# First weight sums of the second block's projections made by two transfers instead of VectorE

## What was changed

For 77 chunks (38 in layer 2, 39 in layer 3: all chunks by seven from c_in to the gates) VectorE no longer makes `s[0]`. GpSimd starts a transfer of 256 KB from memory, quarter 2 into `s[0]`; when that has landed it starts a second one, which adds quarter 3 to it. Both follow TensorE's release of the buffer (`w_used`, when it begins the chunk before). The loop is placed at the head of GpSimd's work in the layer and begins when the layer's norm is known (`rstd_ready`). VectorE makes `s[2]`, waits for the second transfer, and makes `s[1]` and `s[3]`.

```diff
+BY_DMA = {FAST_FROM[_L, "c_in"] + _i: 0 for _L in range(DEPTH, 2 * DEPTH) for _i in range(1 + (_L == DEPTH), 40)}
+BY_DMA = {_f: _n for _n, _f in enumerate(BY_DMA)}
...
 def weights_by_dve(v, seven, ring, f):
...
-    e.tensor_tensor(s[:, 0, :], w[:, 2, :], w[:, 3, :], ALU.add).then_inc(sems.sum_by_dve, 1)
-    e.tensor_tensor(s[:, 2, :], w[:, 0, :], w[:, 2, :], ALU.subtract).then_inc(sems.sum_by_dve, 1)
-    e.wait_ge(sems.sum_by_dve, 4 * SUMMED[f] + 1)
+    if f in BY_DMA:
+        e.tensor_tensor(s[:, 2, :], w[:, 0, :], w[:, 2, :], ALU.subtract).then_inc(sems.sum_by_dve, 2)
+        e.wait_ge(sems.first_summed[f % 2], 16 * first_sums(f))
+    else:
+        e.tensor_tensor(s[:, 0, :], w[:, 2, :], w[:, 3, :], ALU.add).then_inc(sems.sum_by_dve, 1)
+        e.tensor_tensor(s[:, 2, :], w[:, 0, :], w[:, 2, :], ALU.subtract).then_inc(sems.sum_by_dve, 1)
+        e.wait_ge(sems.sum_by_dve, 4 * SUMMED[f] + 1)
     e.tensor_tensor(s[:, 1, :], s[:, 0, :], w[:, 0, :], ALU.subtract).then_inc(sems.sum_by_dve, 1)
...
+def first_sum_by_dma(g, seven, w, f):
+
+    e, sems, c = g.e, g.sems, FAST[f] - DEPTH * CHUNKS1
+    s = seven.s[:, f % 2, 0, :]
+    e.wait_ge(sems.w_used, FAST[f - 2] + 1)
+    e.dma_start(s, w[c][:, 2 * BANK:3 * BANK]).then_inc(sems.first_copied, 16)
+    e.wait_ge(sems.first_copied, 16 * (BY_DMA[f] + 1))
+    e.dma_start(s, w[c][:, 3 * BANK:4 * BANK], accum_op=ALU.add).then_inc(sems.first_summed[f % 2], 16)
...
 def second_pool(g, m, L, w):
...
+    e.wait_ge(sems.rstd_ready, 3 * L + 2)
+    for i in range(OPENING[3 * L + 1], 40):
+        first_sum_by_dma(g, m.seven_x, w, FAST_FROM[L, "c_in"] + i)
     for hd in range(RET_HEADS):
```

More of the change, by code:

```diff
@@ L231, in __init__ @@
         self.sum_by_pool = sem("sum_by_pool")
+        self.first_copied = sem("first_copied")
+        self.first_summed = [sem(f"first_summed{i}") for i in range(2)]
         self.tx_by_dve = sem("tx_by_dve")
@@ L1031, in weights_by_pool, with first_sums @@
     e.tensor_tensor(s[:, 3, :], w[:, 1, :], s[:, 1, :], ALU.subtract).then_inc(sems.sum_by_pool, 1)
+def first_sums(f):
+    return sum(_f <= f and (f - _f) % 2 == 0 for _f in BY_DMA)
+def first_sum_by_dma(g, seven, w, f):
[5 more added lines that the diff above has]
+    e.dma_start(s, w[c][:, 3 * BANK:4 * BANK], accum_op=ALU.add).then_inc(sems.first_summed[f % 2], 16)
 def tokens_by_dve(v, m, seven, n, at):
@@ L2631, in second_dve, with second_pool @@
     seen.check(L)
-def second_pool(g, m, L):
+def second_pool(g, m, L, w):
     e, sems, seen = g.e, g.sems, g.seen
@@ L2934, in _ @@
                 for L in range(DEPTH, 2 * DEPTH):
-                    second_pool(g, m2, L)
+                    second_pool(g, m2, L, w2)
                     feed_by_pool(g, m2, L, "up")
```

## The program it belongs to

```python
def mixer_sublayer(u, cos, sin, w_in, b_gate, ...):
    p = u @ w_in                                   # (256 x 1024) @ (1024 x 10240)
    q, k, v, g_ret, c_in, gates = jnp.split(p, cuts, axis=-1)
    q = rotary(q.reshape(...), cos, sin) * (RET_QK_DIM ** -0.5)
    k = rotary(k.reshape(...), cos, sin)
    o = head_group_norm(chunk_retention(q, k, v), ret_gn_g)
    y_a = (jax.nn.silu(g_ret) * o) @ w_ret_out
    a, b = jnp.split(c_in, 2, axis=-1)
    c = causal_dwconv(a * jax.nn.sigmoid(b), conv_dw_w, conv_dw_b)
    ...

def second_block(x, ...):
    for l in range(DEPTH):                         # DEPTH = 2
        u = rms_norm_2(h, norm_mix_g[l])
        h = h + mixer_sublayer(u, ...)
        ...
```

## Where the time went without the edit

| what | value |
|---|---|
| median of three runs (lowest to highest) | 3228.64 us (3228.56 to 3230.27) |
| the profiled execution: its own time, and its span | 3230.48 us, 3228.7 us |
| TensorE matmul busy, share of the span | 3211.5 us, 99% |
| VectorE / ScalarE / GpSimd busy | 2284.9 / 675.0 / 268.2 us |
| stretch 1850 to 1920 us, inside the changed stage: matmul busy / VectorE busy | 70.00 / 64.69 us |
| the same stretch: DMA share, GB/s, granted TensorE clock | 0.48, 166, 1.00 |
| longest single wait of TensorE matmuls in the span | 1.9 us |
| mean of one combination `s[0]` (line 1009), 330 of them | 686 ns |

### Profiler output for the unedited kernel

One profiled execution on the slowest core, in us unless ns is written; L12 is line 12 of the kernel. 1 busy time (PEld: TensorE's weight loads), 2 busy tenths in 40 slices (PEclk: granted clock), 3 DMA queues, 4 the chain that ended last, 5 costly groups with the idle time before them and its releaser, 6 DMA issues.

```text
span 3228.7 us, 58890 instructions
## 1 busy us (share of the span) xinstructions
PE 3211.5 (99%) x24790; PEld 3046.4 (94%) x24790; DVE 2284.9 (71%) x5089; ACT 675.0 (21%) x1641; POOL 268.2 (8%) x338
## 2 busy tenths in 40 slices
PE   9999999999999999999999999999999999999998
PEld 9999889899999998898999999879999999889998
DVE  5657667376666576673776798877786898877785
ACT  1113432211111134422211111211211111212211
POOL 0202000001102020000011000200022000200031
PEclk9999999999999999999999999999999999999999
DMA  5444444344444443443544444344444444343443
GB/s 201 167 154 139 142 141 145 113 165 166 168 168 170 157 139 136 146 147 110 193 169 158 157 170 170 118 158 145 144 170 162 165 170 170 118 156 122 167 170 131
DMA packets 89640, 497.47 MB, mean 154 GB/s; under 512 B 25088, under 2 KB 29600, under 8 KB 30368
## 3 DMA queue, kind: packets, MB, share of 16 engines
q1 hardware_dynamic: 70608, 489.45, 44.0%
q10 hardware_dynamic: 18768, 4.25, 0.6%
HBM read 491.55 MB, written 2.11 MB: 153 GB/s over the span
## 4 chain that ended last, share of the span: by engine, by line
PE 95%; DVE 4%; ACT 1%; issue 0%; DMA 0%; DVEq 0%; ACTq 0%
PE bank L345 88%; PE bank L512 1%; PE bank L1978 1%; DVE arena L1012 1%; DVE arena L1010 1%; DVE arena L1014 1%; PE bank L2712 0%; PE bank L2770 0%; PE bank L2032 0%; PE bank L2751 0%; DVE arena L1009 0%; ACT arena L2342 0%; PE bank L1959 0%; DVE arena L2605 0%; DVE arena L2612 0%
## 5 line engine op out<-in xcount | busy, mean ns | idle before, releaser
L345 PE MATMUL bank<-arena 128*128 128x128 f32 x8928 | 1055.8, 275 | 1.5 <-DVE arena L1014 1.4
L345 PEld LDWEIGHTS bank<-arena 128*128 128x128 f32 x8928 | 1025.7, 192 | 2.3 <-DVE arena L1014 2.3
L345 PE MATMUL bank<-arena,ring 128*128 128x128 f32 (+1 forms) x6240 | 983.6, 311 | 1.0 <-ACT arena L848 1.0
L345 PEld LDWEIGHTS bank<-arena,ring 128*128 128x128 f32 x6240 | 889.3, 192 | 58.1 <-issue 2.9
L345 PE MATMUL bank<-xT,ring 128*128 128x128 f32 (+1 forms) x5184 | 782.7, 306 | 0.0
L345 PEld LDWEIGHTS bank<-xT,ring 128*128 128x128 f32 x5184 | 716.3, 191 | 40.0 <-issue 0.7
L965 ACT ACTIVATE arena<-bank 128x128 f32<-128x128 f32 x298 | 82.6, 277 | 1084.5 <-PE bank L345 1079.0
L1009 DVE TENSOR_TENSOR arena<-ring 128x512 f32<-128x512 f32 x330 | 226.3, 686 | 110.6 <-PE bank L345 110.6
L1063 DVE TENSOR_TENSOR arena<-arena,bank 128x256 f32<-128x256 f32 x298 | 124.5, 418 | 214.6 <-ACT arena L965 213.6
L345 PE MATMUL bank<-xT,arena 128*128 128x128 f32 x1824 | 240.9, 275 | 0.0
L1014 DVE TENSOR_TENSOR arena<-ring,arena 128x512 f32<-128x512 f32 x330 | 231.7, 702 | 11.4
(11 more groups left out here) (324 smaller groups left out, 2256.4 us busy)
## 6 DMA issues: line engine op xcount, KB each, us to landing
ring<-w SPq DMA_DIRECT2D x461, 1024.0 KB, 4.9
ring<-w SPq DMA_DIRECT2D x4, 256.0 KB, 5.8
hT<-hT_d ACTq DMA_DIRECT2D x4, 256.0 KB, 6.5
arena<-blocks_d ACTq DMA_DIRECT2D x4, 256.0 KB, 5.6
arena<-base_d ACTq DMA_DIRECT2D x16, 64.0 KB, 4.3
arena<-memT_d SPq DMA_DIRECT2D x1, 1024.0 KB, 8.0
outT<-hT SPq DMA_DIRECT2D x4, 256.0 KB, 2.5
arena<-dmask_d SPq DMA_DIRECT2D x1, 768.0 KB, 9.4
```

What stands on the lines that cost most here:

```text
L345: ins = self.e.matmul(out, lhsT, rhs, start=start, stop=stop)
```

## A guess before measuring

TensorE was taken to bound the stage at 6.25 us a chunk. To 3228.6 us came 17 us for the openings and about 8 us for chunks that just miss: 3254 us, range 3238 to 3305.

## Timing with the edit

Change in run time: +8.1%.

The changed kernel takes 3489.39 us (median of 8 runs, 3486.28 to 3492.82) against 3229.93 us for the kernel before (8 runs too): a ratio of 1.0805, 95% interval 1.0794 to 1.0817, or 260 us slower. The prediction was 3254 us with a range of 3238 to 3305.

The account below looks back on a forecast made before the run.

Parts of the forecast that it names:

- VectorE's relief buys nothing: In the chunks by seven, 53 us of sums leaving VectorE buy almost nothing, since TensorE bounds the stage; credited 0.
- The bound of 9.1 us: Time from the start of the chunk before within which the chained transfers must land for s[1]: 6.25 + 3.6 - 0.7.
- The rule that 1 us beyond the bound costs 0.5 us a chunk: In the steady chunks, a pair 1 us later than 9.1 us costs about 0.5 us a chunk, 40 us in all.
- The pair's latency of 8.5 us: Copy plus adding transfer, counted from the start of the chunk before, estimated at 8.5 us, just inside about 9.1.
- chunks that just miss: Steady chunks whose pair of transfers lands slightly too late for s[1]: about 8 us in all.
- The price of a wait: Loss in the steady chunks from a late pair: about 0.5 us a chunk for 1 us beyond the bound.
- The openings, 17 us: At each layer's first chunk the norm waits behind the first pair: 10 us lost in layer 3, 7 in layer 2.
- The costly side: An adding transfer that takes 7 us makes the latency 12 us and costs 1.5 us on each chunk: over 3340 us.
- the floor of a pair at 5 us: Two chained transfers need at least 5 us, as a 256 KB transfer in a quiet queue landed in 2.5 us.

## Afterwards

### Why the prediction was wrong

The main cause of the 260 us is the latency of the two chained transfers in the steady run of chunks. The sum reached VectorE 13.3 us after the start of the chunk before, where about 9.1 us would have been in time, and with only two buffers no pair may start earlier. With the same bytes and the same adds but four buffers the kernel took 3260.1 us in place of 3489.39: 229 of the 260 us went.

- **VectorE's relief buys nothing** was right. TensorE bounded the stage before; 49 us less VectorE work shortened no chunk.
- **The bound of 9.1 us** on the pair was right: in a timeline of the changed kernel a pair of 13.3 us made TensorE wait 4.0 us, and 13.3 - 9.1 = 4.2. The rule that 1 us beyond the bound costs 0.5 us a chunk came out too: 4.2 us beyond it gives 2.1 x 77 = 162 us, and TensorE's matmuls waited 156.3 us for `s[1]`. The prediction gave no reason for the half; the trace does: while TensorE waits, the next pair runs ahead, so only every second chunk waits (37 of 77).
- **The pair's latency of 8.5 us, "just inside"**, is the step that failed, and with it the term of 8 us for "chunks that just miss", which measured 229 us with the clock that its waits cost. In a pair that ran with no ring load beside it, at the opening of layer 3, copy and add took 3.5 + 4.2 = 7.7 us, 8.5 with 0.8 us from release to issue: the estimate. In the stage each of them starts within a microsecond of a 1 MB ring load, and the add also runs beside the next pair's copy: 5.5 + 7.1, together 12.5 us, and 0.8 to issue are the 13.3. I had counted the contention, but too small. Two plain transfers in place of copy and add still took 3414.0 us, so the adding is part of it and not the main cause; a single plain transfer took 3241.4 us.
- **The price of a wait** lacked a term. Each pause of about 4 us was followed by matmuls at 0.21 to 0.24 us a record, where 0.12 is the mean at full speed; the granted clock in a stretch of 70 us inside the stage fell from 1.00 to 0.82. The same 24790 matmul instructions were busy for 90.5 us longer. Idle time (171.3 us) and slower matmuls (90.5 us) make up the whole difference of the profiled spans, 261.8 us. With four buffers the pauses went and the clock in that stretch read 1.00 again.
- **The openings, 17 us**, were right in the sum: with only the first chunk of each layer summed by transfers the kernel took 3250.0 us, 20 us more than before (interval 16 to 26). The waits alone were shorter than forecast, 14.9 us; longer matmuls, 3.1 us, are again the term that was left out. VectorE takes its work in order, so the norm stood behind the wait for the pair.
- **The costly side** was named (a pair of 12 us, over 3340 us) but left outside the range of 3238 to 3305.

The prediction put the floor of a pair at 5 us, from 2.5 us for 256 KB in a quiet queue; that row is a store which SyncE issues at the end of the kernel. The same list of the page before has loads of 256 KB:

```profile
ring<-w SPq DMA_DIRECT2D x4, 256.0 KB, 5.8
hT<-hT_d ACTq DMA_DIRECT2D x4, 256.0 KB, 6.5
arena<-blocks_d ACTq DMA_DIRECT2D x4, 256.0 KB, 5.6
```

Two of these and 0.8 us to issue would have given an estimate of 12.0 to 13.8 us.

The parts add up by the runs: 229 us for transfers that could not start early enough, with the clock that their waits cost; 21 us for the two openings, which went when VectorE made those two chunks' sums; and 9 us that stay even then (3239.0 us, runs from 3230.8 to 3244.9, against 3229.9). In the trace of the slowest of those runs GpSimd's chain of copy, wait and add took 7.3 us a pair at the start of layer 3 and 6.43 in layer 2, against 6.25 a chunk, and TensorE waited for it. That this chain is the cause of the 9 us rests on that one trace; a kernel that issues copies ahead of the adds was not run.

The Trainium skill, "DMA: Bandwidth & Descriptors", section "Anatomy of one DMA — SWDGE (gpsimd) path", fits one such transfer by about 2.0 us plus its bytes at 436 GB/s: an estimate of 2.6 us for 256 KB and 2.15 us for 64 KB. The quickest landings of the copy come near it (3.2 and 2.2 us); its medians, 6.0 and 5.0 us, do not. So the measurement decides: for transfers that run beside the ring loads of this stage the fit is too short.

### What to carry to other kernels

When work leaves an engine for a chain of transfers, what counts is the chain's time to landing beside the traffic of that stage, against the time between the release of its buffer and the first use; take it from transfers that land inside the stage, not from a quiet one. If it does not fit, give it depth before anything else: two more buffers took back 229 of 260 us here. A chain that one engine issues in order must also keep the pace of the stage, or it uses up the depth. And a wait that is put into an in-order engine's queue delays everything behind it, so keep it out of the place where the next thing is on the critical path.

### What the runs showed of the hardware

- An adding transfer keeps the DMA engines busy more than twice as long as a plain one of the same size. In the stretch 1830 to 1900 us the DMA share was 0.48 in the kernel before, 0.59 with one plain 256 KB transfer a chunk, and 0.86 with a copy and an add a chunk (four buffers): 0.11 for a plain one, 0.27 for one that adds, although each brings about 41 GB/s (166, 207 and 248).
- An add of 256 KB that started beside a 1 MB load and the next pair's copy took 5.9 to 9.5 us from issue to landing, in the pairs that made a chunk wait. With the copy beside it but no 1 MB load it took 4.1 us (issued at 2643.81), with neither 4.0 to 4.3 us, and with a 1 MB load but no copy 4.8 us, which the trace has only once (at 2650.11).
- TensorE was busy for 70.00 of 70 us, at a granted clock of 1.00, beside 248 GB/s and a DMA share of 0.86.
- Behind pauses of 3.8 to 6.5 us the clock fell to its lower level: the row of 16 matmuls after each took 3.4 to 3.8 us, and by the next chunk such rows were back at 1.95 to 2.06. Behind two pauses of 1.1 and 1.2 us, in the kernel with four buffers and the first chunks by VectorE, such a row took 2.05 us, and behind its one of 4.6 us 3.79.
